# Moving a sample's softmax steps to earlier units of the output projection

## What was changed

The table of units changes. For samples 0 to 6 `tile_maxima, turn_maxima, head_maxima, spread, exp` stood at units 22, 24, 25, 26, 27 and now stand at 22, 23, 24, 25, 26; the two probability pieces move from units 30 and 31 to 28 and 29. For the last sample they stood at 12, 14, 15, 16, 17 with pieces at 20 and 21, and now at 12, 13, 14, 15, 16 with pieces at 18 and 19; its values move from 22 to 25 to 20 to 23, totals from 27 to 25, the division from 28 to 26, `project` from 29 to 28 and `mix` from 30 to 29. For a sample whose rest runs among the next one's units, TensorE's totals move from unit 11 to 9 and VectorE's division from 12 to 11; VectorE's total stays at unit 8.

```diff
         names = ("tile_maxima", "turn_maxima", "head_maxima", "spread", "exp")
-        at.update(zip(names, (at["score1"] + d for d in (1, 3, 4, 5, 6))))
-        items[CACHED], items[CACHED + 1] = at["exp"] + 3, at["exp"] + 4
+        at.update(zip(names, range(at["score1"] + 1, UNITS)))
+        items[CACHED], items[CACHED + 1] = at["exp"] + 2, at["exp"] + 3
         if last:
-            at.update(values=at["exp"] + 5, total=27, divide=28, project=29, mix=30, turn_mixed=31)
+            at.update(values=at["exp"] + 4, total=25, divide=26, project=28, mix=29, turn_mixed=31)
         return {u: j for j, u in items.items()}, at
-    VALUES, SUM, TOTAL, DIVIDE = 0, 8, 11, 12
+    VALUES, TOTAL, DIVIDE = 0, 9, 11
...
-                    if u == SUM and exists(i - 1, DB):
+                    if u == TOTAL - 1 and exists(i - 1, DB):
                         total(i - 1)
```

## The computation

```python
def attn_sample(q_nope, q_rope, ckv, kr, cache_ckv_l, cache_kr_l, page_table, w_uk, w_uv):
    past_ckv = cache_ckv_l[page_table].reshape(db, -1, KV_LORA)
    past_kr = cache_kr_l[page_table].reshape(db, -1, ROPE_DIM)
    q_abs = jnp.einsum('bthd,khd->bthk', q_nope, w_uk)
    s_past = jnp.einsum('bthk,bsk->bhts', q_abs, past_ckv) + jnp.einsum('bthr,bsr->bhts', q_rope, past_kr)
    ...
    sc = jnp.concatenate([s_past, s_new], axis=-1).astype(jnp.float32) * SM_SCALE
    p = jax.nn.softmax(sc, axis=-1).astype(ckv.dtype)
    o_lat = (jnp.einsum('bhts,bsk->bthk', p[..., :n_past], past_ckv)
             + jnp.einsum('bhts,bsk->bthk', p[..., n_past:], ckv))
    o = jnp.einsum('bthk,khv->bthv', o_lat, w_uv)

def combine(x, gate, att, g_att, pool, g_pool, w_out):
    mixed = jnp.concatenate([att * jax.nn.silu(g_att), pool * jax.nn.silu(g_pool)], axis=-1)
    return x + gate[:, None, :] * jnp.einsum('bte,ed->btd', mixed, w_out)
```

## The kernel as it stood

| | before |
|---|---|
| median of 3 runs, us | 1544.7 (1542.59 to 1547.81) |
| profiled execution, us | 1544.7 |
| its span, us | 1543.0 |
| TensorE (PE) busy in the span | 1397.3 us, 91% |
| VectorE (DVE) busy | 778.0 us, 50% |
| ScalarE (ACT) busy | 661.4 us, 43% |
| GpSimd (POOL) busy | 539.1 us, 35% |
| output stage | about 1215 to 1543 us of the span |

### Its profile

The page is one execution under the profiler, slowest core; times in us unless marked ns, Lnnn a source line. Parts: engine busy times, 40 slices in busy tenths (PEclk is TensorE's granted clock), DMA queues, the critical chain, the costliest instruction groups (busy, mean ns, idle before and its releaser), DMA issues. The chain is left out here.

```text
span 1543.0 us, 23911 instructions
## 1 busy us (share of the span) xinstructions
PE 1397.3 (91%) x8312; PEld 1124.5 (73%) x8312; DVE 778.0 (50%) x1507; ACT 661.4 (43%) x1296; POOL 539.1 (35%) x458
## 2 busy tenths in 40 slices
PE   7788879999999768999999999999993699999997
PEld 1478769999999646777777777777772476666665
DVE  0587623222222177676666666767524344444443
ACT  0255422222221155657666666666673133333331
POOL 0355523222222243434343443434342433333320
PEclk9899989999999889999999999999997799999998
DMA  9343231111110200000000000000007655666620
GB/s 367 91 142 128 72 96 56 56 56 55 54 41 28 77 6 4 8 12 8 12 8 16 4 15 4 15 4 11 10 9 222 214 163 188 181 180 186 187 84 29
DMA packets 80692, 119.54 MB, mean 77 GB/s; under 512 B 17442, under 2 KB 63682, under 8 KB 78402
## 3 DMA queue, kind: packets, MB, share of 16 engines
q1 hardware_dynamic: 67980, 75.64, 17.2%
q0 software_dynamic: 3456, 27.26, 4.9%
q10 hardware_dynamic: 9168, 15.50, 2.9%
HBM read 95.73 MB, written 22.90 MB: 77 GB/s over the span
## 5 line engine op out<-in xcount | busy, mean ns | idle before, releaser
L1181 POOL TENSOR_TENSOR pt_lo<-pt,pt_hi 128x512 fp32r<-128x512 f32 (+2 forms) x160 | 171.3, 1071 | 256.4 <-ACT pt_hi L1086 256.1
L1085 ACT ACTIVATE pt<-att_ps_s 128x512 f32<-128x512 f32 (+1 forms) x320 | 170.2, 532 | 144.6 <-PE att_ps_s L1340 79.5
L1241 DVE TENSOR_REDUCE mx<-att_ps_p 128x1 f32<-128x512 f32 (+2 forms) x300 | 177.2, 606 | 95.5 <-PE att_ps_p L1310 75.2
L1252 DVE TENSOR_TENSOR pt_lo<-pt,pt_hi 128x512 fp32r<-128x512 f32 (+1 forms) x160 | 122.4, 765 | 95.2 <-ACT pt_hi L1086 93.9
L1086 ACT ACTIVATE pt_hi<-att_ps_s 128x512 fp32r<-128x512 f32 (+1 forms) x320 | 169.3, 529 | 0.0
L108 PE MATMUL mix_ps_u<-mix_h_hi,wb_hi 128*128 128x256 f32 x512 | 146.2, 286 | 0.0
L110 PE MATMUL mix_ps_u<-mix_h_hi,wb_lo 128*128 128x256 f32 x512 | 144.9, 283 | 0.0
L109 PE MATMUL mix_ps_u<-mix_h_lo,wb_hi 128*128 128x256 f32 x512 | 144.8, 283 | 0.0
L108 PE MATMUL att_ps_o<-pt_hi,v_hi 128*128 128x512 f32 (+1 forms) x320 | 126.8, 396 | 9.8 <-DVE pt_lo L1252 8.5
L108 PE MATMUL out_ps_y<-wo_hi,mixed_hi 128*128 128x512 f32 x272 | 122.4, 450 | 12.0 <-POOL mixed_lo L1963 11.5
L1338 PE MATMUL att_ps_s<-q_hi,k_hi 97*128 97x512 f32 (+1 forms) x320 | 118.6, 371 | 1.6 <-issue 1.6
(11 more groups left out here) (339 smaller groups left out, 3192.8 us busy)
## 6 DMA issues: line engine op xcount, KB each, us to landing
ada<-in_ada_w_dram SPq DMA_DIRECT2D x8, 1536.0 KB, 14.9
lat_x<-in_x_prompt_dram SPq DMA_DIRECT2D x16, 512.0 KB, 4.2
mix_x<-in_x_prompt_dram SPq DMA_DIRECT2D x16, 512.0 KB, 3.6
x_rows<-in_x_prompt_dram SPq DMA_DIRECT2D x16, 512.0 KB
out_dram<-y ACTq DMA_DIRECT2D x16, 512.0 KB, 7.4
lat_wraw<-in_w_in_dram POOLq DMA_DIRECT2D x8, 768.0 KB
gate_att_scratch<-gate_a SPq DMA_DIRECT2D x16, 256.0 KB, 2.3
pool_scratch<-mixed SPq DMA_DIRECT2D x32, 128.0 KB, 2.1
```

Source lines behind the costliest of these rows:

```text
L1085: act.activation(pt[:, k % 2, 0:n], ps_s[:, k % 2, 0:n], ACT.Exp, scale=SCALE)
L1181: pool.tensor_tensor(ph[1][:, k % 4, 0:n], pt[:, k % 2, 0:n], ph[0][:, k % 4, 0:n].bitcast(F32), ALU.subtract).then_inc(p_lo_ready[1], 1)
L1241: dve.tensor_reduce(mx[:, I % 2, r, c:c + 1], chunk_bank(g, n)[:, 0:width], AX.X, ALU.max).then_inc(chunk_read, 1)
L1252: dve.tensor_tensor(ph[1][:, k % 4, 0:n], pt[:, k % 2, 0:n], ph[0][:, k % 4, 0:n].bitcast(F32), ALU.subtract).then_inc(p_lo_ready[0], 1)
```

## On the chip

New time over old: 1.0093, so slower.

| | before | after |
|---|---|---|
| median, us | 1544.28 (1541.93 to 1547.81, 5 runs) | 1558.52 (1556.51 to 1560.98, 5 runs) |
| ratio, 95% interval | | 1.0093 [1.0075, 1.0112] |
| profiled execution, us | 1544.7 | 1564.0 |
| its span, us | 1543.0 | 1562.3 |

The change costs 14.2 us. The profiled execution after is a long one, 5.5 us above its median, so the trace is read per sample and not by its total.

The account below looks back on a forecast made before the run. The prediction took TensorE as the limit in the output stage, from about 1215 us on. It added 7.4 us for softmax, 3.5 us for totals and about nothing for the last sample: plus 10 to 11 us, 1555.0 us, range 1548.0 to 1561.0.

Parts of the forecast that it names:

- The totals: TensorE's totals come about 2.0 us earlier against 1.0 us slack: new wait 0 to 1 us, say 0.5 a sample, 3.5 us.
- The softmax chain: Scores to probabilities keeps its length with two units fewer: 1.39 us becomes idle; 1.06 us net a sample, 7.4 us in seven.
- The give-back: Value matmuls' wait for the second probability piece, about 0.3 us a sample, goes, as the piece has three units instead of one.
- Sample 6's totals: Counted like every sample's totals: 1.0 us slack, new wait of 0 to 1 us, say 0.5 us.
- The last sample: Loses one unit at its softmax, gets back a wait ahead of its values, loses a little at totals: about nothing net.
- The way to the other side: GpSimd's pass comes earlier, the small maximum shrinks from 1.95 to 0.16 us, time near 1540 us; chance of faster 0.05.

## Looking back

### Why the prediction was right in direction and short in two terms

**The main cause.** Moving the steps to earlier units does not shorten what they wait for. Three waits of TensorE grew or appeared: for the maxima 6.3 to 10.4 us, for the exponentials none to 4.7 us, for the small sums behind the totals 0.3 to 6.0 us; 2.9 us ahead of the value matmuls went. The totals are about half of the loss: moved alone, they took the kernel from 1543.8 to 1552.5 us (0.51%); put back alone in the changed kernel, they left 1551.4 us (0.48%), the softmax steps' half. The whole was 1544.3 to 1558.5 us (0.93%).

**The softmax chain: right.** The prediction said that the way from scores to probabilities keeps its length and holds two units fewer, 2 x 0.69 us. The small maximum kept its 1.95 us, the wait ahead of the transpose grew from 1.12 to 1.82 us, and one of 0.84 us came ahead of the probabilities. In the changed kernel with the tile maximum written to PSUM, whose trace has no low clock in samples 0 to 5, turning the probability pieces one unit later took the period of a sample from 37.95 to 37.26 us, by the 0.69 us of that unit. Net of the wait given back at the value matmuls, the prediction had 1.06 us a sample. With only the softmax steps moved it is 1.43 us (39.03 - 37.60), and some 1.2 us if the two low-clock stretches' 0.6 us each are taken out: (5 x 1.43 - 1.2) / 5. The give-back was a little too large: the prediction read 0.3 us in sample 3 and counted it in all seven, but before, only samples 0, 1 and 3 waited there, 0.7 us in all.

**The totals: the step in the prediction whose term was mis-sized.** It set 2.0 us of earlier arrival against 1.0 us of slack, which makes 1.0 us, and then wrote 0.5 us for a range of 0 to 1. Moved alone the totals cost 0.91 us a sample. The idle time that the profile shows there is 0.58 us on average in samples 0 to 5, near the 0.5; the time lost by the starts of the matmuls is more (0.85 us for a wait of 0.68 us in sample 3). Nothing softened it: VectorE's total still stood at unit 8, behind the value matmuls' end and a copy, in both kernels. In both, too, one of its small operations (0.56 to 2.05 us in samples 0 to 6, 0.22 us in sample 7) ends within 0.05 us of the end of GpSimd's pass. That the pass holds it is read from this, and no run took the pass away from it.

**Sample 6's totals: the same step, wrong for another reason.** The prediction read the slack of 1.0 us in sample 3 and took it for all. Sample 6's totals stand among the last sample's units, and there was no slack: before, TensorE already waited 0.3 us for the sums, with one small VectorE operation at 2.05 us. Two units earlier it waits 2.5 us (the operation takes 1.98 us), and around the end of that wait the granted clock fell to 0.50, which the prediction did not reckon with. In the traces the way from sample 6's transpose of the maxima to sample 7's is 30.57 us before and 35.60 us after; with the totals moved alone it is 35.10 us, 4.5 us more, and with only the softmax steps moved 31.15 us, 0.6 us more. So the totals of this one sample cost some 4.5 us against the 0.5 us in the sum.

**The last sample: about nothing was predicted, and it gave back time.** Its own totals do not wait in either trace. The wait of 2.2 us ahead of its value matmuls went, and with it the low clock from 1510.8 to 1514.3 us that followed it before; a wait of 0.76 us ahead of its probabilities came. From its transpose to the end the same work took some 2.8 us less in the trace after.

**The clock: left out of the sum.** TensorE's clock fell to the lower level, 1.2 GHz, in samples 2 and 5 of the changed kernel's trace, each time about 1 us after a wait of 1.8 us for the maxima. Over the profiled kernels: of the 12 waits of 1.8 us (samples 2 to 5 of the changed kernel, with the totals put back, and with the pieces later) 7 had such a stretch behind them, of the same kernels' 6 waits of 1.58 us (samples 1 and 6) none. The four kernels with at most 1.2 us there (before, totals alone, tile maximum in PSUM, and that with the pieces later) had none in 24. These are seven executions, one of each kernel, so the share is rough, and why a wait of 1.58 us had none stays open. The two levels are those of the Trainium skill, "TensorE: Matmul & The Clock Gate", section "What's actually happening"; the trace agrees, with granted clocks of 0.50 and 1.00.

**The way to the other side: did not happen.** The prediction's rival was that GpSimd's pass would come earlier and no longer hold the small maximum. It still took 1.80 to 1.94 us in samples 1 to 6. That pass belongs to the sample's second block and follows the first block's end at unit 15, and no step between that and unit 22 had moved. The mechanism in it is real: with the tile maximum in PSUM the operation took 0.16 us in all eight samples and the changed kernel went from 1558.5 to 1548.7 us.

**Why the total was near.** The sum gave 10 to 11 us and the result was 14.2 us, inside the range, in part because misses cancelled. Too small were the totals, by 6 x 0.4 = 2.4 us in samples 0 to 5 and by some 4 us in sample 6, and the low clock behind the waits for the maxima was not in the sum; against these stand the 2.8 us that the last sample gave back. The traces don't part the terms exactly, since the low-clock stretches differ from one execution to the next.

### What to carry to other kernels

A step moved forward in an in-order engine's program gains nothing if what it waits for does not move too: for each one, count the work that stands between the step and its cause, and compare it with the time that the chain takes. Slack of 1.0 us against 2.0 us of move is a wait of 1.0 us; don't halve it. Read the slack in every sample and not in one: here sample 6 had none where sample 3 had 1.0 us, and it was the sample whose small VectorE operation took longest. And look for the low clock behind each new wait of TensorE of the length that had it here, 1.8 us and more.

### What the runs showed of the hardware that was not expected

- A single wait of TensorE of 1.8 us in a stretch that else keeps it busy was followed by a granted clock of 0.50 in 7 of 12 cases, 0.4 to 1.3 us after its end, and one of 1.58 us in none of 6. With a wait of 2.5 us the clock fell in all five kernels that have it (the changed one, the one with only the totals moved, and the changed one with the pieces later, with the tile maximum in PSUM, and with both), from 0.5 us before its end to 1.6 us after it; with the 2.2 us wait ahead of the last sample's value matmuls, in both that have it (the kernel before and the one with only the totals moved).
- A wait behind a slow stretch hides part of it: with the 0.84 us wait for the exponentials in place, a low-clock stretch lengthened the way to the probabilities by 0.5 to 0.7 us (5.67 and 5.88 against 5.19 us), and with the wait filled by a unit by 1.2 us (6.36 to 6.43 against 5.18 us). This fits that removing the wait alone moved the median by only 0.9 us, while the same edit in the kernel without the 1.8 us waits took off 0.50%.
- A 128x1 VectorE operation with both inputs in SBUF takes 1.8 to 1.95 us beside GpSimd's 2.4 us pass, and 0.16 us with one input in PSUM.
